# The decay segments of the second half of the heads move from VectorE to ScalarE

### What is the reference?

```python
def ssd_scan(x, dt, a, bm, cm, h0):
    ...
    acs = jnp.cumsum(dt * a, axis=2)
    causal = jnp.tril(jnp.ones((L, L), bool))[:, :, None, None]
    seg = acs[:, :, :, None] - acs[:, :, None, :]
    decay = jnp.exp(jnp.where(causal, seg, NEG_INF))
    xdt = x * dt[..., None]
    w = jnp.einsum('bcign,bcjgn->bcijg', cm, bm)[..., None] * decay
    y = jnp.einsum('bcijgh,bcjghp->bcighp', w, xdt)
    ...
```

### Which lines change?

Before, ScalarE makes the segments of heads 0 to 7 as relu(bias - acs), and VectorE those of heads 8 to 15 as min(acs - bias, 0); ScalarE takes the exponentials of both halves. After, ScalarE makes the segments of both halves in the same way, the second half's in the step "turn" just before their exponential; the VectorE function and its semaphore are gone.

```diff
             def ssd_decays(u, g):
...
-                if g == 0:
-                    if u == 0:
-
-                        act.wait_ge(S["states_made"], len(X_ORDER))
-                    else:
-                        act.wait_ge(S["s_intra"], 2 * u)
-                    for h in range(8):
-                        last = act.activation(half[:, h, :], acs_b[0:r, h, c:c + n], ACT.Relu,
-                                              bias=tables[0:r, 2, OWN_TABLE + u, h:h + 1], scale=-1.0)
-                    own(last)
+                if u == 0:
+
+                    act.wait_ge(S["states_made"], len(X_ORDER))
                 else:
-                    act.wait_ge(S["s_segs"], u + 1)
-                act.activation(half, half, ACT.Exp, scale=-1.0 if g == 0 else 1.0).then_inc(S["s_mixed"], 1)
+                    act.wait_ge(S["s_intra"], 2 * u)
+                for h in range(8):
+                    last = act.activation(half[:, h, :], acs_b[0:r, 8 * g + h, c:c + n], ACT.Relu,
+                                          bias=tables[0:r, 2, OWN_TABLE + u, 8 * g + h:8 * g + h + 1], scale=-1.0)
+                own(last)
+                act.activation(half, half, ACT.Exp, scale=-1.0).then_inc(S["s_mixed"], 1)
...
-            def ssd_segs(u):
-
-                r, n, _, c = unit(u)
-                dve.wait_ge(M[f"acs_in{u}"], 16)
-                if u == 0:
-                    dve.wait_ge(S["states_made"], len(X_ORDER))
-                else:
-                    dve.wait_ge(S["s_intra"], 2 * u)
-                for h in range(8, NH):
-                    last = dve.tensor_scalar(mix[0:r, h, 0:n], acs_b[0:r, h, c:c + n],
-                                             tables[0:r, 2, OWN_TABLE + u, h:h + 1], 0.0, ALU.subtract, ALU.min)
-                last.then_inc(S["s_segs"], 1)
...
                         ssd_x(u, [0])
                         if u < OT:
                             ssd_mask(u)
-                        ssd_segs(u)
```

More of the change, by code:

```diff
@@ L416, in build_program @@
              "decay_sums decays_ready acs_turned zb_ready acs_rows_kept "
-             "s_x_turned s_xdt s_xde s_gb s_gb_masked s_b_kept s_rows s_picked s_mine s_segs s_mixed s_mix_ready s_into "
+             "s_x_turned s_xdt s_xde s_gb s_gb_masked s_b_kept s_rows s_picked s_mine s_mixed s_mix_ready s_into "
              "s_inter s_intra s_y1 s_y2 s_y s_states s_decayed s_state "
```

### What does the profiler show before the change?

The page is one execution under the profiler, slowest core; times in us unless marked ns, Lnnn a source line. Parts: engine busy times, 40 slices in busy tenths (PEclk is TensorE's granted clock), DMA queues, the critical chain, the costliest instruction groups (busy, mean ns, idle before and its releaser), DMA issues.

```text
span 643.9 us, 13153 instructions; the slowest of 8 cores (636.0 to 643.9 us)
## 1 busy us (share of the span) xinstructions
PE 605.9 (94%) x4508; PEld 579.1 (90%) x4508; DVE 439.3 (68%) x777; ACT 353.9 (55%) x643; POOL 73.3 (11%) x115
## 2 busy tenths in 40 slices
PE   6998998999999999978999999899998999998997
PEld 4897998889999998878999999899996988998997
DVE  2969878605746765679667885857779784638754
ACT  3558658925475544576464653675486434266431
POOL 0130015321310105000010002000011110100000
PEclk8999999989999999989999999899998999799999
DMA  7744574223342417223262224822342434346555
GB/s 202 219 137 130 158 198 130 93 66 99 101 118 80 132 34 220 78 72 121 66 195 69 67 73 102 241 98 80 120 137 93 130 100 121 82 144 197 174 173 188
DMA packets 31056, 81.07 MB, mean 126 GB/s; under 512 B 3344, under 2 KB 13456, under 8 KB 30992
## 3 DMA queue, kind: packets, MB, share of 16 engines
q1 hardware_dynamic: 27360, 67.60, 34.9%
q0 software_dynamic: 3632, 12.64, 7.2%
HBM read 77.23 MB, written 2.73 MB: 124 GB/s over the span
## 4 chain that ended last, share of the span: by engine, by line
PE 63%; DVE 16%; issue 8%; ACT 8%; DMA 3%; DVEq 1%; ACTq 0%; POOL 0%; SPq 0%; POOLq 0%
PE banks L1696 16%; PE banks L1697 16%; PE banks L1698 16%; DVE shared L1363 3%; DVE w_lo L1190 3%; PE banks L1885 3%; DMA w_lo_f<-w_tiles 2%; PE banks L1872 2%; DVE hp_f L1227 2%; PE banks L1828 1%; ACT w_hi L758 1%; PE banks L1829 1%; ACT shared L820 1%; DMA ho_hi_f<-x_t 1%; PE banks L1975 1%
## 5 line engine op out<-in xcount | busy, mean ns | idle before, releaser
L1696 PE MATMUL banks<-hp,w_hi 128*128 128x258 f32 (+2 forms) x544 | 167.0, 307 | 1.1 <-DVE w_lo L1190 1.1
L1363 DVE SCALAR_TENSOR_TENSOR shared<-shared,params_sb 128x385 f32<-128x385 f32 (+3 forms) x126 | 96.1, 762 | 100.5 <-POOL shared L590 55.3
L1697 PE MATMUL banks<-hp,w_hi 128*128 128x258 f32 (+2 forms) x544 | 163.7, 301 | 0.0
L1698 PE MATMUL banks<-hp,w_lo 128*128 128x258 f32 (+2 forms) x544 | 163.5, 301 | 0.0
L758 ACT ACTIVATE w_hi<-w_lo_f 128x1024 fp32r<-128x1024 f32 x110 | 115.5, 1051 | 80.1 <-DMA w_lo_f<-w_tiles 70.4
L1190 DVE TENSOR_TENSOR w_lo<-w_lo_f,w_hi 128x1024 fp32r<-128x1024 f32 x103 | 126.8, 1234 | 42.0 <-ACT w_hi L758 40.9
L1696 PE MATMUL banks<-ho_hi,w_hi 128*128 128x264 f32 (+3 forms) x432 | 131.3, 304 | 2.2 <-DVE shared L1259 1.0
L1698 PE MATMUL banks<-ho_hi,w_lo 128*128 128x264 f32 (+3 forms) x432 | 126.9, 294 | 0.0
L1697 PE MATMUL banks<-ho_lo,w_hi 128*128 128x264 f32 (+3 forms) x432 | 126.9, 294 | 0.0
L1696 PEld LDWEIGHTS banks<-hp,w_hi 128*128 128x128 f32 x544 | 103.3, 190 | 1.9 <-issue 1.7
L1697 PEld LDWEIGHTS banks<-hp,w_hi 128*128 128x128 f32 x544 | 103.2, 190 | 0.0
(11 more groups left out here) (248 smaller groups left out, 895.7 us busy)
## 6 DMA issues: line engine op xcount, KB each, us to landing
w_lo_f<-w_tiles SPq DMA_DIRECT2D x110, 512.0 KB, 3.6
row_tile<-x_rows POOLq DMA_DIRECT2D x10, 512.0 KB, 3.8
hp_f<-x_t SPq DMA_DIRECT2D x2, 1032.0 KB, 15.2
hp_f<-x_t POOLq DMA_DIRECT2D x2, 1032.0 KB, 10.5
hp_f<-acs_dram POOLq DMA_DIRECT2D x2, 1024.0 KB, 13.8
hp_f<-x_t SPq DMA_DIRECT2D x2, 776.0 KB, 7.6
hp_f<-x_t POOLq DMA_DIRECT2D x2, 776.0 KB, 7.6
y_t<-shared SPq DMA_DIRECT2D x8, 132.0 KB, 2.8
```

The source lines that it names most:

```text
L1363: ins = dve.scalar_tensor_tensor(acc[:, i % 3, H0:n], pre[:, slot, j:n - H0 + j], conv_wb[:, c, j:j + 1], acc[:, i % 3, H0:n], ALU.mult, A ...
L1696: pe.matmul(out, w_hi[:, w, k, :], hi[:, k, :], start=k == 0, stop=False)
L1697: pe.matmul(out, w_hi[:, w, k, :], lo[:, k, :], start=False, stop=False)
L1698: mm = pe.matmul(out, w_lo[:, w, k, :], hi[:, k, :], start=False, stop=k == KT - 1)
```

### What were the times without the change?

| what | value |
|---|---|
| time, median of 3 runs | 651.46 us (647.36 to 678.85) |
| profiled execution: its time | 645.75 us |
| profiled execution: span of its slowest core | 643.9 us |
| TensorE busy, matmuls | 605.9 us (94%) |
| VectorE busy | 439.3 us (68%) |
| ScalarE busy | 353.9 us (55%) |
| GpSimd busy | 73.3 us (11%) |
| chain that ended last | TensorE 63%, VectorE 16%, issue 8%, ScalarE 8%, DMA 3% |

### Did it help?

The edit cost 0.61% of the run time.

| | before | after | ratio, 95% interval |
|---|---|---|---|
| first measurement, 20 runs each | 647.57 us | 652.02 us | 1.0061 [1.0044, 1.0078] |
| second measurement on another chip, 23 and 12 runs | 652.27 us | 653.29 us | 1.0032 [1.0013, 1.0052] |

The medians are of all runs; the ratios leave disturbed runs out, on both sides. The kernel became slower by 2 to 4 us (0.0032 and 0.0061 of about 650 us).

The account below looks back on a forecast made before the run. The prediction took TensorE to be held up by whichever of VectorE and ScalarE runs late, VectorE in unit 0. It added about 2 us of unit 0 delay to 651, giving 653 us, 8 times in 10 between 648 and 658.

Parts of the forecast that it names:

- a late weight copy in the first unit (unit 0): Unit 0, ScalarE: eight new segments go ahead of the weight copy starting at 479.60, which then ends near 483.2.
- VectorE's relief in unit 0 is worth nothing: Unit 0: removing 2.40 us of VectorE segments was nearly free; VectorE idled 0.60 us anyway, the low part starting at 477.99.
- The low part begins about 2.3 us later: Unit 0, VectorE: the low part that begins at 480.96 begins near 483.3, shifting VectorE's chain by about 2.3 us.
- about 2 us are carried on: Behind unit 0's low part VectorE has nearly no idle time, so about 2 us carry through to the end.
- less overlap with GpSimd: Unit 0: VectorE's idle gap leaves less overlap with GpSimd, so 0.3 us is taken off the delay.
- ScalarE can absorb its share in unit 1: Unit 1, 508 to 513 us: ScalarE, busy 3.62 of 5 us, can probably absorb its new segments.
- A longer low clock in unit 0: Unit 0: the longer stall may hold TensorE's low clock longer, costing another 1 to 3 us.
- The sample unit counts nothing: Sample unit: its segments are small, so nothing is counted for them.

### Why was the prediction right on the side and on unit 0, and which of its steps failed?

The prediction said 653 us from 651 (a ratio of 1.003), slower by about 2 us through a late weight copy in the first unit (unit 0), and the change measured 1.0061 [1.0044, 1.0078] and, on another chip, 1.0032 [1.0013, 1.0052]. That the measured 652.02 and 653.29 us lie so near 653 is in part luck: the 651 it starts from is the median of three runs, one of them 678.85 us, and 20 runs of the same kernel gave 647.57. Against that, the first measurement lost about twice the 2 us forecast.

**The main cause: ScalarE's new segments in unit 0 stand ahead of a weight copy (the high part of a weight tile) that VectorE needs for the low part.** Eight segments (2.44 us) put that copy 2.55 us later behind the first segment, VectorE stands idle for 2.25 us where it had no wait, and its chain carries the delay to TensorE, which waits 2.8 us for the mixed decays. Both waits are there on all eight cores, and neither is on any core of the kernel before. From the first segment to the second state update, unit 0 took 28.3 us before and 30.7 after, as a mean over the cores. With the change in unit 0 alone the kernel measured 1.0024 [0.9995, 1.0052] and showed the same 30.7 us; with the eight segments merely added on ScalarE, and VectorE's work left as it was, 1.0022 [1.0004, 1.0040]; with the whole change moved behind the copy in ScalarE's queue, 1.0006 [0.9988, 1.0024] and 28.7 us. In unit 0 it is therefore the place in the queue of the engine that received the work that costs, and not the work itself. This is enough for about 2 us of the kernel: with the extra segments alone the mean of the eight cores' spans rose by 2.3 us [1.6, 2.9], with the whole change by 2.3 [1.7, 2.9]. It is not shown to be the only loss: the intervals of the ratios still touch, and with the change moved behind the copy the mean span was still 1.9 us [1.3, 2.5] longer.

**VectorE's relief in unit 0 is worth nothing: right.** The prediction read the idle 0.60 us behind VectorE's segments as room that hid them. After the change the same low part waits 2.93 us and begins as late as before, 5.92 against 5.91 us behind ScalarE's first segment.

**The low part begins about 2.3 us later, and about 2 us are carried on: right to the first state update, then too little.** The low part came 2.34 us later (11.22 - 8.88). The first state update of unit 0 began 25.24 us behind the first segment (497.68 - 472.44), against 23.20: 2.04 us. The prediction took off 0.3 us for less overlap with GpSimd, and that is what the rows show between the two. Before, two VectorE instructions that ran beside one of GpSimd took 0.32 and 0.84 us longer than the 0.43 and 1.22 us they take alone; after, one took 0.86 us longer than its 0.42. These are rows of the kernel before (core 3):

```profile
482.62 0.75 DVE L1401 SCALAR_TENSOR_TENSOR at_lo_f<-at_lo_f,shared 128x264 f32<-128x264 f32 x1
...
485.90 2.06 DVE L1190 TENSOR_TENSOR w_lo<-w_lo_f,w_hi 128x1024 fp32r<-128x1024 f32 x1
```

and of the kernel after (core 2):

```profile
485.68 1.28 DVE L1407 TENSOR_TENSOR at_lo<-at_lo_f,at_hi 128x264 fp32r<-128x264 f32 x1
```

On two of the eight cores the first update came only 1.2 us later, as VectorE's sum of the outputs took 1.14 us there and not 1.93. By the second update the delay was 2.4 us on the core shown and 2.2 to 2.4 on all. In between stands one idle time of VectorE of 0.46 us, on this row of the kernel after, core 2:

```profile
501.77 1.14 DVE L1462 SCALAR_TENSOR_TENSOR hp_f<-shared,params_sb 128x128 f32<-128x128 f32 x4 [0.46 <-DVE shared L1458]
```

Before, the instruction began 0.10 us behind the end of the one it waits for (499.01, 498.22 + 0.69). The named releaser is the instruction just before it, which had ended at 501.31; what held VectorE is not shown. But it is no part of the late copy. It stands, 0.46 or 0.47 us long, on all eight cores of every run in which VectorE's segments of unit 0 are gone, also where the change is moved behind the copy and the first update is not late, and on no core where VectorE keeps them. So taking the work from VectorE not only brought nothing here: about 0.4 us of the 2.4 came with it.

**ScalarE can absorb its share in unit 1: this step failed.** The prediction took ScalarE's 3.62 busy us of 5 as room. But in unit 1, too, the segments stand ahead of a weight copy, and what counts is the idle time just ahead of that copy. On ScalarE of the kernel before (core 3) it was 1.33 us:

```profile
505.99 1.06 ACT L758 ACTIVATE w_hi<-w_lo_f 128x1024 fp32r<-128x1024 f32 x1 [6.79 <-PE banks L1698]
...
509.88 1.06 ACT L758 ACTIVATE w_hi<-w_lo_f 128x1024 fp32r<-128x1024 f32 x1 [1.33 <-DMA w_lo_f<-w_tiles]
```

The 2.45 us of new segments do not fit into it, and after (core 2) the copy follows ScalarE's work without a wait, 5.01 us behind the copy before it and not 3.89:

```profile
508.81 1.06 ACT L758 ACTIVATE w_hi<-w_lo_f 128x1024 fp32r<-128x1024 f32 x1 [7.38 <-DMA w_lo_f<-w_tiles]
...
510.31 2.45 ACT L966 ACTIVATE shared<-hp_f,tables 128x128 f32<-128x128 f32 x8
512.85 1.06 ACT L969 ACTIVATE shared<-shared 128x1024 f32<-128x1024 f32 x1
513.82 1.04 ACT L758 ACTIVATE w_hi<-w_lo_f 128x1024 fp32r<-128x1024 f32 x1
```

So the low part waits longer. VectorE, kernel before (core 3), from the first half's product to the second low part and the sum of the outputs:

```profile
503.28 0.69 DVE L1430 TENSOR_TENSOR shared<-banks,tables 128x512 f32<-128x512 f32 x1 [0.72 <-PE banks L1916]
...
511.04 1.23 DVE L1190 TENSOR_TENSOR w_lo<-w_lo_f,w_hi 128x1024 fp32r<-128x1024 f32 x1 [2.07 <-ACT w_hi L758]
...
520.58 1.14 DVE L1478 SCALAR_TENSOR_TENSOR hp_f<-shared,params_sb 128x128 f32<-128x128 f32 x4
```

Kernel after (core 2):

```profile
506.25 0.69 DVE L1427 TENSOR_TENSOR shared<-banks,tables 128x512 f32<-128x512 f32 x1 [0.73 <-PE banks L1899]
...
514.96 1.23 DVE L1187 TENSOR_TENSOR w_lo<-w_lo_f,w_hi 128x1024 fp32r<-128x1024 f32 x1 [3.16 <-ACT w_hi L758]
...
524.49 1.93 DVE L1462 SCALAR_TENSOR_TENSOR hp_f<-shared,params_sb 128x128 f32<-128x128 f32 x4
```

The low part begins 8.71 us behind the product, not 7.76: VectorE, with 2.4 us less to do, comes 0.95 us later. Its wait there is 3.15 or 3.16 us on all eight cores, against 1.51 to 2.63 before; as a mean over the cores the low part begins 8.4 us behind the product, against 7.8, and on two of the eight it is not later. Its sum of the outputs then falls beside GpSimd's scaling of the state, and grows from 1.14 to 1.93 us; before, GpSimd's instruction began at 522.00, when the sum had ended (521.72). These are GpSimd's and TensorE's rows of the kernel after:

```profile
524.96 1.04 POOL L728 TENSOR_TENSOR state<-state,tables 128x512 f32<-128x512 f32 x1 [3.80 <-PE banks L1936]
```

```profile
527.49 1.10 PE L1958 MATMUL banks<-shared,hp_f 128*128 128x512 f32 x2 [1.65 <-DVE state L1471]
```

So TensorE waits 1.65 us for a state update it hardly waited for. The sum grew in this way on all eight cores after, also on the two where the low part is not later, and on none before, so the late low part alone does not explain it. This wait of TensorE is 1.39 to 1.68 us on all eight, where before two cores had one of 0.5 us. In the second measurement six cores of eight show both. Unit 1 took 27.1 us before, 26.6 with the change in unit 0 alone, and 27.6 and 27.4 in the two measurements of the whole change: the prediction left out about 0.8 to 1.0 us there, as a mean over cores that differ by more than that. With unit 1 and the sample unit changed alone, the mean of the eight spans rose by 1.8 us [1.2, 2.3], so there is a loss. The kernel's time, which goes by the slowest core, measured 0.9999 [0.9978, 1.0020] all the same: the spans of cores 4 to 7 grew by 2.9 us and those of cores 0 to 3, of which one was the slowest in each run, by 0.7.

**A longer low clock in unit 0: not seen.** TensorE's granted clock from 493 to 498 and from 498 to 503 us was 0.51 and 0.81 on the core shown before, and 1.00 and 0.75 on the one after. Over the whole span, in the second measurement, the mean granted clock of the cores was 0.972 before and 0.973 after. Where the first measurement's loss beyond the second's comes from stays open; the two intervals overlap.

**The sample unit counts nothing: right in the total**, as far as 1.0026 and 1.0032, without and with it, can tell, but not for the reason given. The prediction called its segments small. They are small in elements and not in time: eight of them took VectorE 2.03 us before (core 3), and ScalarE 1.63 us after (core 2).

```profile
530.15 2.03 DVE L1451 TENSOR_SCALAR shared<-hp_f,tables 64x8 f32<-64x8 f32 x8
```

```profile
540.20 1.63 ACT L966 ACTIVATE shared<-hp_f,tables 64x8 f32<-64x8 f32 x8
```

### What carries over to other kernels?

Work moved to an engine with a lower busy share is priced by what stands behind it in that engine's queue: find the next instruction there that another engine waits for, and see whether it has slack. On the engine that gives the work away, look at the idle time just behind the work; if it ends on a third party, the relief only makes that idle time longer. Before giving up such a move, try the same work behind the copy that others wait for: here that took unit 0 from 30.7 to 28.7 us, though the loss in unit 1 stayed. Where the time goes by the slowest of several cores, look at the others too: a loss on them does not show in it, and here, with unit 1 and the sample unit changed alone, the mean of the eight spans rose by 1.8 us where the time measured 0.9999.

### What did the runs show of the hardware?

The same four VectorE instructions on two inputs in SBUF took 1.14 us alone and 1.93 us when a GpSimd instruction of 1.04 us, which also reads SBUF, began beside them. The Trainium skill, "SBUF — State Buffer", section "SBUF: two separate sides", says that a VectorE operation with two SBUF inputs and a GpSimd operation that reads SBUF share a port pair that one of them holds for a whole instruction while the other blocks; the growth of 0.79 us agrees with that.

Eight segments took ScalarE 2.44 us at either place. The Trainium skill, "ScalarE: Activation LUTs", section "What ACT_TABLE_LOAD costs", gives about 280 ns and 0.833 ns an element for an instruction with a bias from memory, and an overlap of about 93 ns between two; an estimate from these, 387 ns for the first and 294 ns for each of the seven others, is 2.44 us, and the trace agrees.
